# Opening RMS norm of a two-block transformer: sums of squares taken by rows, reciprocal roots spread through PSUM

### What does this kernel compute?

```python
EPS = 1e-6
def rmsnorm(x, g):
    xf = x.astype(jnp.float32)
    y = xf * lax.rsqrt(jnp.mean(xf * xf, axis=-1, keepdims=True) + EPS)
    return (y * g.astype(jnp.float32)).astype(x.dtype)

def first_block(x, meta_tokens, norm_mix_g, w_in, ...):
    meta = jnp.broadcast_to(meta_tokens[None].astype(x.dtype), (b, N_META, x.shape[-1]))
    h = jnp.concatenate([meta, x], axis=1)
    a = rmsnorm(h, norm_mix_g[i])
    proj = a @ w_in[i]
    q, k, v, qi, ki, wi, cu, cb, cc, ga, gb = jnp.split(proj, PROJ_SPLITS, axis=-1)
    ...
```

### What does the change do?

The squares are summed along rows as x lies in memory, 512 elements at a time with an accumulated sum for each row, two row blocks on ScalarE and two on VectorE; the meta rows are a fifth column. The root and the reciprocal are then 128x5. Five diagonals made from them are multiplied by ones, which puts the reciprocal root of every row on all partitions in PSUM, and the scaled column is written to PSUM and read from there. The meta rows and the gains of the norm are turned ahead of x, the columns of x are turned into four PSUM banks by a fixed list, the first two weight panels are loaded directly behind x, and the other small vectors are turned after the panel "ki". The declarations of semaphores and the load helper that only moves are left out.

```diff
@@ -217,6 +217,7 @@
         r_u = region(4 * KC * N)
         u0 = r_u[0]
         U = place(r_u, "U", [P, KC, N])
+        SQX = place(again(r_u, u0), "SQX", [P, 2, QB, T])
         ru2 = again(r_u, u0)
         H = place(ru2, "H", [P, KC, T])
 
@@ -245,11 +246,8 @@
 
         r_t = region(4 * (4 * T + QB * 256 + 2 * T + 4 * T))
         t0 = r_t[0]
-        SQ = place(r_t, "SQ", [P, 2, N])
-        TN = place(r_t, "TN", [P, 2, N])
-        RT = place(r_t, "RT", [P, N])
-        RSTD = place(r_t, "RSTD", [P, N])
-        SSM = place(r_t, "SSM", [P, N])
+        DG = place(r_t, "DG", [P, N])
+        SQM = place(r_t, "SQM", [META, D])
         rt2 = again(r_t, t0)
         RL = place(rt2, "RL", [P, 2, N])
         VTT = place(rt2, "VTT", [P, 2, N])
...
@@ -374,6 +375,15 @@
                 return PJ[:, 0, p % 2, :]
             return PJ[:, p % 2, p % 4 // 2 if name in FOUR_DEEP else 0, :]
 
+        def across(bank):
+
+            at = (bank + 1) * BANK - META
+            return PS[:, :, :].rearrange("p b n -> p (b n)")[:, at:at + N]
+
+        ROW_BANK = [0, 1, 2, 3, 0, 1, 0, 1]
+        RSTD_AT = 4
+        NORMED_AT = [6, 2]
+
         def cols(ap, w):
 
             return ap.rearrange("p (a n) -> p a n", a=2) if w == N else ap
...
@@ -398,18 +408,32 @@
         @block.sync
         def _(sp):
             sp.dma_start(XM[:], meta_tokens).then_inc(meta_loaded, 16)
+            sp.dma_start(VR[V_MIX:V_MIX + KC, 0, :], norm_mix_g.rearrange("o (c p) -> (o c) p", p=P)).then_inc(gain_loaded, 16)
             for h in range(2):
                 half_d = slice(h * (D // 2), (h + 1) * (D // 2))
                 sp.dma_start(XR[:, :, half_d], x[0].rearrange("(t p) d -> p t d", p=P)[:, :, half_d]).then_inc(x_loaded[h], 16)
 
 
+            w1, w2 = w_in[0], w_in_2[0]
+
+            def load(slot, src, free):
+
+                if free is not None:
+                    sp.wait_ge(panel_done, free)
+                k, b = src.shape[0] // P, src.shape[1] // P
+                sp.dma_start(RAW[:, slot, 0:k * b].rearrange("p (k b) c -> p k (b c)", b=b),
+                             src.rearrange("(k p) c -> p k c", p=P)).then_inc(raw_loaded[slot], 16)
+
+            load(0, w1[:, C_KI:C_KI + P], None)
+            load(1, w1[:, C_QI:C_QI + P], None)
...
 
-            w1, w2 = w_in[0], w_in_2[0]
-            load(0, w1[:, C_KI:C_KI + P], None)
-            for p in range(1, 5):
+            for p in range(2, 5):
                 load(p % SLOTS, w1[:, C_QI + (p - 1) * P:C_QI + p * P], p - SLOTS + 1 if p >= SLOTS else None)
             for name, c0 in (("q", C_Q), ("k", C_K), ("v", C_V), ("cu", C_CU), ("cc", C_CC)):
                 run(FIRST[name], 2, columns(w1, c0))
...
@@ -660,28 +672,33 @@
             b_t = (BH[:, :, :], BL[:, :, :])
 
 
+            mix = (a_lo, A_USE["mix"])
             pe.wait_ge(consts_ready, 5)
             pe.wait_ge(meta_loaded, 16)
             for k in range(KC):
+                nc.tensor.transpose(PB7[:, k * META:(k + 1) * META], XM[:, k * P:(k + 1) * P], ident[0:META, 0:META])
+            pe.wait_ge(gain_loaded, 16)
+            nc.tensor.transpose(PB7[:, P:P + KC], VR[V_MIX:V_MIX + KC, 0, :], ident[0:KC, 0:KC]).then_inc(gain_turned, 1)
+            for k in range(KC):
                 if k % (KC // 2) == 0:
                     pe.wait_ge(x_loaded[k // (KC // 2)], 16)
-                if k >= 2:
-                    pe.wait_ge(h0_ready, k - 1)
+                if k >= 4:
+                    pe.wait_ge(h0_ready, (1, 2, 5, 6)[k - 4])
+                if k == 5:
+                    pe.wait_ge(dg_act, 2)
+                    pe.wait_ge(dg_dve, 3)
+                    mm(PS[:, RSTD_AT, BANK - META:BANK], ones[0:META, :], DG[0:META, T:N], start=True, stop=True)
+                    mm(PS[:, RSTD_AT + 1, :], ones[:], DG[:, 0:T], start=True, stop=True).then_inc(mix_turned, 1)
                 for t in range(QB):
-                    nc.tensor.transpose(PJ[:, k % 2, 0, t * P:(t + 1) * P], XR[:, t, k * P:(k + 1) * P], ident[:])
-                nc.tensor.transpose(PJ[:, k % 2, 1, 0:META], XM[:, k * P:(k + 1) * P], ident[0:META, 0:META]).then_inc(xt_done, 1)
-            pe.wait_ge(vec_loaded, 16 * 15)
+                    last = nc.tensor.transpose(PS[:, ROW_BANK[k], t * P:(t + 1) * P], XR[:, t, k * P:(k + 1) * P], ident[:])
+                last.then_inc(xt_done, 1)
+
+            pe.wait_ge(h0_ready, KC)
+            panel("ki", 0, 0, a_wide, mix, wide=HALF, rows=IDX_DIM + IDX_HEADS)
+            pe.wait_ge(vec_loaded, 16 * 14)
             for t, rows in enumerate((V_ROWS, 88, 88)):
                 last = nc.tensor.transpose(PB6[:, t * P:t * P + rows], VR[0:rows, t, :], ident[0:rows, 0:rows])
             last.then_inc(vec_done, 1)
-
-            pe.wait_ge(ms_added["mix"], KC)
-            for h in range(2):
-                last = mm(PX[:, h, 0:HALF], ones[:], SSM[:, h * HALF:(h + 1) * HALF], start=True, stop=True)
-            last.then_inc(mix_summed, 1)
-
-            mix = (a_lo, A_USE["mix"])
-            panel("ki", 0, 0, a_wide, mix, wide=HALF, rows=IDX_DIM + IDX_HEADS)
             stage("qi", a_x, mix)
 
             pe.wait_ge(freed["act"], LETGO["qi"]["act"])
@@ -1005,29 +1022,50 @@
             for e, credit in ((freed["act"], CREDIT), (v_ready, 1), (pt_ready, 1), (y_ready, 1)):
                 act.sem_inc(e, credit)
 
-            def square(k):
-                act.wait_ge(h0_ready, k + 1)
-                if k >= 2:
-                    act.wait_ge(ms_added["mix"], k - 1)
-                go(SQ[:, k % 2], H0[:, k], ACT.Square).then_inc(sq_ready["mix"], 1)
-
-            for k in range(KC):
+            act.wait_ge(const_step, 8)
+            go(small[:, 127:128], eps_t[:], ACT.Sqrt)
+            act.wait_ge(gain_turned, 1)
+            go(VEC[:, 0, V_MIX:V_MIX + KC], PB7[:, P:P + KC], ACT.Copy)
+            go(H0[:, :, 0:META], PB7[:, 0:P].rearrange("p (k m) -> p k m", m=META), ACT.Copy).then_inc(gain_ready, 1)
+            act.wait_ge(sums_cleared, 1)
+            go(SQM[:], XM[:], ACT.Square, accum_out=small[0:META, 68:69]).then_inc(sq_act, 1)
+
+            def residual_rows(k):
                 act.wait_ge(xt_done, k + 1)
-                go(H0[:, k, META:N], PJ[:, k % 2, 0, :], ACT.Copy)
-                go(H0[:, k, 0:META], PJ[:, k % 2, 1, 0:META], ACT.Copy).then_inc(h0_ready, 1)
-                if k >= 1:
-                    square(k - 1)
-            square(KC - 1)
+                go(H0[:, k, META:N], PS[:, ROW_BANK[k], :], ACT.Copy).then_inc(h0_ready, 1)
+
+            def high(k):
+                act.wait_ge(mix_normed, k + 1)
+                go(XH[:, k], across(NORMED_AT[k % 2]), ACT.Copy).then_inc(a_hi, 1)
+
+            for h in range(2):
+                act.wait_ge(x_loaded[h], 16)
+                for t in range(2):
+                    go(SQX[:, h, t], XR[:, t, h * T:(h + 1) * T], ACT.Square, accum_out=small[:, 64 + 5 * h + t:65 + 5 * h + t]).then_inc(sq_act, 1)
+                if h == 0:
+                    residual_rows(0)
+                    residual_rows(1)
+            act.wait_ge(sq_total, 1)
+            go(small[:, 79:84], small[:, 74:79], ACT.Sqrt, bias=eps_t[:], scale=1.0 / D).then_inc(root_ready, 1)
+            residual_rows(2)
+            act.wait_ge(rstd_mix, 1)
+            for t in range(2, QB):
+                go(DG[:, t * P:(t + 1) * P], ident[:], ACT.Copy, scale=small[:, 84 + t:85 + t]).then_inc(dg_act, 1)
+            for k in range(3, 6):
+                residual_rows(k)
+            high(0)
+            residual_rows(6)
+            high(1)
+            residual_rows(7)
+            for k in range(2, KC):
+                high(k)
+            act.wait_ge(h0_ready, KC)
             act.dma_start(h_scratch, H0[:, :, META:N]).then_inc(h_stored, 16)
             act.wait_ge(vec_done, 1)
-            for t, n in enumerate((V_ROWS, 4 * FFC, 4 * FFC)):
-                last = go(VEC[:, t, 0:n], PB6[:, t * P:t * P + n], ACT.Copy)
+            go(VEC[:, 0, KC:V_ROWS], PB6[:, KC:V_ROWS], ACT.Copy)
+            for t in (1, 2):
+                last = go(VEC[:, t, 0:4 * FFC], PB6[:, t * P:t * P + 4 * FFC], ACT.Copy)
             last.then_inc(vec_ready, 1)
-            act.wait_ge(mix_summed, 1)
-            go(cols(RT[:], N), PX[:, :, 0:HALF], ACT.Sqrt, bias=eps_t[:], scale=1.0 / D).then_inc(rt_ready["mix"], 1)
-            for k in range(KC):
-                act.wait_ge(normed["mix"], k + 1)
-                go(XH[:, k], TN[:, k % 2], ACT.Copy).then_inc(a_hi, 1)
 
             def slot_of(name, i):
                 return (FIRST[name] + i) % 2
@@ -1379,26 +1417,36 @@
             settled()
             step(stt(out=DIST[:], in0=DIST[:], scalar=-1.0, in1=DIST[:], op0=ALU.mult, op1=ALU.max))
 
-            for k in range(KC):
-                dve.wait_ge(sq_ready["mix"], k + 1)
-                if k == 0:
-                    nc.vector.tensor_copy(SSM[:], SQ[:, 0]).then_inc(ms_added["mix"], 1)
-                else:
```

(46 more changed lines are left out.)

### Where does the old version spend its time?

How to read it: one execution, slowest core, us unless ns; L and a number is a source line. 1 busy time by engine, 2 the same in 40 slices (tenths; PEclk the granted TensorE clock), 3 DMA queues, 4 the chain that set the end, 5 groups by cost and what they waited for, 6 DMA issues and landing times.

```text
span 1616.1 us, 23267 instructions
## 1 busy us (share of the span) xinstructions
PE 1567.0 (97%) x7899; PEld 1299.8 (80%) x7899; DVE 829.0 (51%) x1149; ACT 388.5 (24%) x769; POOL 926.7 (57%) x545
## 2 busy tenths in 40 slices
PE   4999999999999999999999999999999999999998
PEld 3769999987777788888888888767877887888886
DVE  6257860144343356543254145778745772674575
ACT  4121120033324002210010012455454330220122
POOL 4545555544443567666665766653546765666663
PEclk9999999999999999999999999999999999999999
DMA  4322323312222433333333333321122333333322
GB/s 163 83 77 79 92 79 91 92 53 65 65 65 65 147 94 97 99 91 99 96 93 102 92 100 95 92 78 53 53 70 74 92 91 91 100 96 93 102 78 92
DMA packets 267028, 142.59 MB, mean 88 GB/s; under 512 B 6381, under 2 KB 263685, under 8 KB 266837
## 3 DMA queue, kind: packets, MB, share of 16 engines
q1 hardware_dynamic: 264757, 139.23, 29.6%
q10 hardware_dynamic: 2208, 2.49, 0.4%
HBM read 137.38 MB, written 4.19 MB: 88 GB/s over the span
## 4 chain that ended last, share of the span: by engine, by line
PE 86%; DVE 8%; issue 2%; ACT 2%; DMA 1%; DVEq 0%; POOL 0%; ACTq 0%; SPq 0%; POOLq 0%
PE PS L600 65%; PE PS L598 11%; PE PS L853 1%; PE PS L765 1%; PE PS L746 1%; ACT T L1342 1%; DVE T L1872 1%; DVE CT L1517 1%; PE PS L699 1%; DVE PS L1868 1%; PE PS L944 1%; PE PS L756 1%; PE PS L671 1%; PE PS L898 1%; DVE AL L1547 0%
## 5 line engine op out<-in xcount | busy, mean ns | idle before, releaser
L534 POOL TENSOR_SCALAR WH<-RAW 128x1024 fp32r<-128x1024 f32 (+1 forms) x259 | 283.2, 1093 | 643.3 <-DMA RAW<-in_w_in_dram 301.6
L536 POOL TENSOR_TENSOR WL<-RAW,WH 128x1024 fp32r<-128x1024 f32 (+1 forms) x259 | 628.6, 2427 | 21.6
L600 PE MATMUL PS<-BH,WH 128*128 128x512 f32 x928 | 366.5, 395 | 2.2 <-POOL WL L536 1.8
L600 PE MATMUL PS<-BL,WH 128*128 128x512 f32 x928 | 361.9, 390 | 0.0
L600 PE MATMUL PS<-BH,WL 128*128 128x512 f32 x928 | 361.6, 390 | 0.0
L600 PE MATMUL PS<-AH,WH 128*128 128x512 f32 x528 | 206.7, 392 | 4.3 <-DVE AL L1547 2.1
L600 PEld LDWEIGHTS PS<-BH,WH 128*128 128x128 f32 x928 | 174.4, 188 | 43.8 <-issue 5.4
L600 PE MATMUL PS<-AL,WH 128*128 128x512 f32 x528 | 205.8, 390 | 1.8 <-DVE AL L1547 1.4
L600 PE MATMUL PS<-AH,WL 128*128 128x512 f32 x528 | 205.5, 389 | 0.0
L600 PEld LDWEIGHTS PS<-BH,WL 128*128 128x128 f32 x928 | 174.4, 188 | 36.8 <-issue 1.4
L600 PEld LDWEIGHTS PS<-BL,WH 128*128 128x128 f32 x928 | 174.5, 188 | 36.7
(11 more groups left out here) (296 smaller groups left out, 1941.1 us busy)
## 6 DMA issues: line engine op xcount, KB each, us to landing
RAW<-in_w_in_dram SPq DMA_DIRECT2D x89, 512.0 KB, 3.5
RAW<-in_w_ff_up_dram SPq DMA_DIRECT2D x44, 512.0 KB, 3.7
RAW<-in_w_gate_dram SPq DMA_DIRECT2D x22, 512.0 KB, 3.7
RAW<-in_w_up_dram SPq DMA_DIRECT2D x22, 512.0 KB, 3.7
RAW<-in_w_down_dram SPq DMA_DIRECT2D x16, 512.0 KB, 4.0
RAW<-in_w_ff_down_dram SPq DMA_DIRECT2D x16, 512.0 KB, 4.1
RAW<-in_w_out_dram SPq DMA_DIRECT2D x10, 512.0 KB, 4.1
RAW<-in_w_conv_out_dram SPq DMA_DIRECT2D x8, 512.0 KB, 4.1
```

What stands on the lines that cost most here:

```text
L534: nc.gpsimd.tensor_scalar(WH[:, slot, 0:kc], RAW[:, slot, 0:kc], 1.0, 1.0, ALU.mult, ALU.mult).then_inc(w_hi, 1)
L536: nc.gpsimd.tensor_tensor(WL[:, slot, 0:kc], RAW[:, slot, 0:kc], WH[:, slot, 0:kc].bitcast(F32), ALU.subtract).then_inc(w_ready, 1)
L600: last = mm(bank_of(name, i)[0:rows], w[:, w_at, k, 0:rows], a[:, k, :], start=st, stop=sp_)
```

### How long did it take before?

| | before |
|---|---|
| median of three runs | 1617.87 us |
| the profiled execution's own time | 1617.82 us |
| its span in the trace | 1616.1 us |
| PE busy | 1567.0 us (97%) |
| DVE (VectorE) busy | 829.0 us (51%) |
| ACT (ScalarE) busy | 388.5 us (24%) |
| POOL (GpSimd) busy | 926.7 us (57%) |

### What was expected?

A serial chain up to 43 us was taken to set the end, with TensorE gapless behind it. First low part 15 us earlier, less about 1 us transposes and 2 us collisions: about 12 us net, 1606 us, range 1602.5 to 1610.

### Faster or slower?

Run time went down by 0.86%.

The changed kernel takes 1604.88 us (median; 1603.1 to 1605.93) against 1617.86 us for the kernel before: a ratio of 0.9914 with a 95% interval of 0.9897 to 0.9931, or 13.0 us less.

The account below looks back on a forecast made before the run.

Parts of the forecast that it names:

- That the start of "qi" reaches the end whole: Opening up to 43 us: whatever "qi" gains in its start reaches the end, as TensorE runs without a gap behind it.
- The second half of x at 9.5 us and the squares done at 10.9: Opening loads: second half of x estimated at 9.5 us; two VectorE squares of about 0.69 us each then give 10.9.
- The first low part, 15 us earlier before the price of a collision: Opening chain: the first low part ends near 18.0 us instead of 33.04, 15 us earlier, before anything is given back.
- Sum, root, reciprocal and diagonals: Opening chain after the squares: sum, root and reciprocal of five columns and the diagonals add about 1.8 us (estimate).
- The product: Opening chain after the diagonals: the product takes about 2.1 us, bringing the chain to 14.8 us.
- Small SBUF operations meeting the splits, about 2 us: Opening: small SBUF operations may meet GpSimd's weight splits, which also start earlier; about 2 us given back.
- The transposes of the small vectors between "ki" and "qi", about 1 us: Between "ki" and "qi": the vectors' transposes now stand there and give back about 1 us.
- The seven columns keep their pace: After the first low part: the seven remaining columns keep their pace, as VectorE still does two passes for each.
- Passes with an operand in PSUM are not held up: VectorE passes beside GpSimd: no hold-up expected; 48 elsewhere average 689 ns with GpSimd busy for 57% of the span.
- the way to a slower time that was named: Eight low parts each lose 2.1 us to a split, 17 us against 15, ending about 1620 us; chance of slower 0.02.

### Why was the prediction right, and which of its terms were mis-sized?

The main cause is the shorter serial chain of sum and root in the opening. "qi", behind which TensorE runs without a gap, started at 31.04 us instead of 43.31 us, and the time fell by 13.0 us, from 1617.86 to 1604.88 us. With the sums by columns put back into the changed kernel, and no split beside them, it took 1610.97 us and "qi" started at 36.93 us.

The starts of "qi" in five kernels divide the 12.27 us; in the second to the fourth, no pass of VectorE stands behind one of GpSimd's splits, but for one scaled column of the second (1.21 instead of 0.77 us):

| step | "qi" starts at | worth |
|---|---|---|
| kernel before | 43.31 us | |
| its weight splits kept apart from VectorE's passes | 38.63 us | -4.7 us |
| earlier loads, early small transposes, normalising through PSUM, sums still by columns | 36.93 us | -1.7 us |
| sums by rows, root and reciprocal of 128x5 | 27.95 us | -9.0 us |
| changed kernel: its first split runs beside two diagonals | 31.04 us | +3.1 us |

The forecast was 12 us less, 1606 us: the first low part 15 us earlier, 2 us given back to collisions and 1 us to the transposes of the small vectors. Measured at the start of "qi", it was 16.0 us with the diagonals kept apart from the split, less 3.1 us for that collision, 0.2 us for the transposes and 0.4 us for the pace of the columns: 12.3 us. The mechanism is as forecast; that the sum came so close is in part luck, as errors of up to 1.1 us in its terms cancel.

Point by point:

- **That the start of "qi" reaches the end whole: right for the whole gain.** The lead was 12.27 us at "qi", 12.2 us at the first residual pass (622.0 to 609.8 us) and 12.9 us at the last. From the start of "qi" to the first residual pass, all eight traces of the six kernels agree within 0.8 us (578.3 to 579.1 us); behind it, single executions scatter by some microseconds. A gain of 3.1 us at "qi", by the diagonals kept apart from the split, is too small to be followed so: a first comparison showed no gain in the time (1604.46 against 1604.88 us), a second one 3.5 us (1600.98 against 1604.52 us), and over ten executions of each kernel the medians lie 1.7 us apart.
- **The second half of x at 9.5 us and the squares done at 10.9: right.** Measured 9.39 and 10.74 us.
- **The first low part, 15 us earlier before the price of a collision: right in sum.** Its end was put near 18.0 us, plus 2 us if small operations met a split. It ended at 20.15 us with that collision, against 33.04 us before; kept apart from the split it ended at 17.06 us. Sum, root, reciprocal and diagonals, put at 1.8 us, then took 1.7 us. The product, put at 2.1 us, took 2.6 us (0.57 and 2.00), behind 3.8 us in which TensorE was idle and at a granted clock of 0.50, the level of 1.2 GHz, from 15 to 20 us; with the diagonals apart it took 1.9 us, at 0.83 (10 to 15 us).
- **Small SBUF operations meeting the splits, about 2 us: right in mechanism, undersized.** One diagonal took 2.43 us instead of 0.27 us, a small one ahead of it 0.56 instead of 0.22 us. Kept apart, the last diagonal is done at 12.37 instead of 14.69 us, and the product behind takes 0.7 us less; together that is the 3.1 us by which "qi" starts earlier. Of the kernel before, only the first low part was named as held up, with 2.1 us; the last add of the squares lost about as much, 2.67 instead of 0.72 us, so that the collisions there were worth 4.7 us. The forecast went by the end of the low part and did not depend on it.
- **The transposes of the small vectors between "ki" and "qi", about 1 us: mis-sized.** They took 0.24 us in the chain.
- **The seven columns keep their pace: nearly.** A column took 1.48 us instead of 1.42 us, some 0.4 us over seven.
- **Passes with an operand in PSUM are not held up: right.** All eight low parts took 0.70 us, even inside a split. With the scaled column in SBUF two of them took 2.0 us and the kernel 1609.24 us. So the way to a slower time that was named, each low part behind a split, did not come about.

The collisions agree with the Trainium skill, "SBUF — State Buffer", section "Who interferes with whom": an instruction of VectorE with two SBUF inputs contends with one of GpSimd that reads SBUF, while one with at most one SBUF input, outside the two-port modes, does not; tensor_scalar can enter such a mode. The low parts show the first two (2.0 us with two SBUF inputs, 0.70 us with one). The diagonals fit the third (2.43 against 0.27 us), though no trace here shows the mode itself.

### What carries over to other kernels?

When a norm stands ahead of everything, count the serial operations between the last input and the first product: sums along the layout in which the data arrives, and a root on 128x5 instead of 128x528, took 9 us out of the chain, more than the removal of VectorE's waits behind GpSimd's splits (4.7 us). Starting loads earlier moves the work that they trigger: look at which short operations of the new chain it will stand beside, and either give them an operand in PSUM (shown here for the low parts) or hold the other engine back by one semaphore. A gain of 0.2% has to be read from the start of the first gapless stage in the trace, and timed side by side over more than a few executions, before it is called lost or won.

### What did the runs show of the hardware?

- Executions of one kernel differ by several microseconds: 16 of the kernel before ran from 1613.95 to 1620.76 us. In the traces, the granted clock falls at gaps of TensorE near 510, 1090 to 1110, 1230 to 1250 us and at the end, and not at the same ones in each execution: at 1230 us it was 0.83 and 1.00 in two executions of the same kernel. The last two groups of products took 1.80 and 6.12 us in an execution with a clock of 0.64 there, and 1.05 and 5.23 us in one with 0.80.
- A delay can cost more than its own length: 2.3 us in the diagonals moved the stage behind by 3.1 us. TensorE was idle 3.8 instead of 1.8 us ahead of the product, which then ran at a granted clock of 0.50 (15 to 20 us), where it was 0.83 with the diagonals apart (10 to 15 us). That the slower pace is the clock's alone is not shown: in the kernel before, pairs of products of 128x264 took 0.62 to 0.72 us from 33.2 to 36.5 us and 0.40 to 0.47 us from 36.9 to 43 us, with a granted clock of 1.00 in both stretches.
